# Constant products on TensorE in the expert stages and in the norms of a two-model chain

### Which function is being tuned?

```python
def rms_norm(x, g, eps=1e-6):
    return x * rsqrt(mean(x * x, -1) + eps) * g

def hier_moe(h, w_group, b_group, w_expert, b_expert, w_gate, w_up, w_down):
    g_logits = hf @ w_group + b_group              # 4 groups
    e_logits = (hf @ w_expert + b_expert)[group]   # 8 experts in the group
    top_p, top_j = lax.top_k(softmax(e_logits), 2)
    gates = g_w[:, None] * top_p / sum(top_p)
    for each chosen expert e of a token:           # 32 experts
        hidden = silu(x @ w_gate[e]) * (x @ w_up[e])
        out += gate * (hidden @ w_down[e])
```

### Which lines change?

A helper `warm` multiplies the identity matrix with the first columns of itself and whatever follows it in the table of constants, into a PSUM area that nobody reads before it is overwritten. It is called in three places. In the expert stages three such products of 512 columns stand between the router's products and the wait for VectorE's choice, in the bank that `pos` uses next. In the last round of experts two products of 512 columns follow each of the first three down tiles, in the bank that the round's first `o` product uses, which is taken earlier for it. In `norm_pe`, for all stages but the first, one product (512 columns behind an expert stage, 256 behind another) stands ahead of the wait for the first half, and two of 128 columns stand ahead of the wait for the second half.

```diff
+def warm(K, pe, out):
+    n = out.shape[1]
+    pe.matmul(out, K.par("ident", 0, 128), K.par("ident", 0, n), start=True, stop=True)
...
 def norm_pe(K, pe, st):
...
             if k == 0:
+                if t == 0 and K.stage_before(st):
+                    warm(K, pe, p[0][:, 0:512 if after_moe(K, st) else 256])
+                elif t and K.stage_before(st):
+                    warm(K, pe, p[6][:, 128:256])
+                    warm(K, pe, p[6][:, 384:512])
                 pe.wait_ge(*K.after(f"{st} xv{t}"))
...
 def moe_pe(K, pe, st):
...
     p = bank(K, pe, st + " pos")
+    for _ in range(3):
+        warm(K, pe, p)
     pe.wait_ge(*K.after(st + " chosen"))
...
         ys = [bank(K, pe, f"{st} y{q}{n}") for n in range(2)]
+        if q == NE // 4 - 1:
+            spare = bank(K, pe, f"{st} o{q}00")
         pe.wait_ge(*K.after(f"{st} hT{q} read"))
         for k in range(4):
...
             r.then_inc(*S.up("free " + name, f"{st} y{q}"))
+            if q == NE // 4 - 1 and k < 3:
+                warm(K, pe, spare)
+                warm(K, pe, spare)
         for t in range(2):
             for n in range(2):
                 pe.wait_ge(*K.after(f"{st} y{q}{n} read"))
-                p = bank(K, pe, f"{st} o{q}{n}{t}")
+                p = spare if q == NE // 4 - 1 and t == n == 0 else bank(K, pe, f"{st} o{q}{n}{t}")
```

### What does the profiler show before the change?

The page is one execution under the profiler, slowest core; times in us unless marked ns, Lnnn a source line. Parts: engine busy times, 40 slices in busy tenths (PEclk is TensorE's granted clock), DMA queues, the critical chain, the costliest instruction groups (busy, mean ns, idle before and its releaser), DMA issues.

```text
span 2756.5 us, 37355 instructions
## 1 busy us (share of the span) xinstructions
PE 2308.1 (84%) x16364; PEld 1755.5 (64%) x16364; DVE 1261.5 (46%) x1882; ACT 936.8 (34%) x1350; POOL 2.4 (0%) x8
## 2 busy tenths in 40 slices
PE   8878766666687866666699999999999999989999
PEld 6666322221364421121199998889979999988997
DVE  2575222221393311111156468765545647865554
ACT  3133100000123100000155557745444455764543
POOL 0000000000000000000000000000000000000000
PEclk9998888888897988888899999999999999999999
DMA  6102999999805799999944343444544435344442
GB/s 272 61 1 90 400 428 428 428 427 427 379 16 246 290 428 428 427 428 427 420 155 167 143 167 140 160 172 172 184 168 161 176 126 185 121 153 162 175 184 99
DMA packets 48393, 663.18 MB, mean 241 GB/s; under 512 B 5344, under 2 KB 5600, under 8 KB 7648
## 3 DMA queue, kind: packets, MB, share of 16 engines
q1 hardware_dynamic: 47648, 657.39, 59.3%
q0 software_dynamic: 576, 3.32, 0.3%
HBM read 659.64 MB, written 1.05 MB: 240 GB/s over the span
## 4 chain that ended last, share of the span: by engine, by line
PE 50%; DMA 28%; DVE 11%; ACT 9%; issue 2%; SPq 0%; DVEq 0%; ACTq 0%
DMA ring<-w_dram 28%; PE ps L2345 7%; PE ps L2347 7%; PE ps L2346 7%; ACT r L2322 3%; PE ps L1817 3%; DVE r L2333 3%; PE ps L1230 2%; PE ps L827 2%; PE ps L852 2%; PE ps L3189 1%; PE ps L3187 1%; PE ps L3188 1%; DVE arena L2133 1%; PE ps L2387 1%
## 5 line engine op out<-in xcount | busy, mean ns | idle before, releaser
L2333 DVE TENSOR_TENSOR r<-ring,r 128x1024 fp32r<-128x1024 f32 (+1 forms) x360 | 502.4, 1404 | 383.6 <-ACT r L2322 382.8
L2345 PE MATMUL ps<-r 128*128 128x256 f32 x2112 | 609.7, 289 | 14.4 <-DVE arena L2924 5.7
L2346 PE MATMUL ps<-r 128*128 128x256 f32 x2112 | 599.5, 284 | 0.0
L2347 PE MATMUL ps<-r 128*128 128x256 f32 x2112 | 599.1, 284 | 0.0
L2322 ACT ACTIVATE r<-ring 128x1024 fp32r<-128x1024 f32 (+1 forms) x360 | 425.0, 1198 | 314.9 <-PE ps L2347 161.9
L827 PE MATMUL ps<-ring,arena 128*32 128x512 f32 x1984 | 296.9, 730 | 205.8 <-DMA ring<-w_dram 205.7
L2345 PEld LDWEIGHTS ps<-r 128*128 128x128 f32 x2112 | 406.9, 193 | 22.4 <-issue 6.2
L2346 PEld LDWEIGHTS ps<-r 128*128 128x128 f32 x2112 | 407.4, 193 | 0.2
L2347 PEld LDWEIGHTS ps<-r 128*128 128x128 f32 x2112 | 406.9, 193 | 0.0
L827 PEld LDWEIGHTS ps<-ring,arena 128*32 128x32 f32 x1984 | 62.4, 122 | 430.2 <-DMA ring<-w_dram 217.1
L1029 DVE TENSOR_TENSOR arena<-ps,arena 128x512 f32<-128x512 f32 x16 | 11.1, 692 | 471.0 <-PE ps L827 471.0
(11 more groups left out here) (433 smaller groups left out, 3424.1 us busy)
## 6 DMA issues: line engine op xcount, KB each, us to landing
ring<-w_dram SPq DMA_DIRECT2D x301, 2048.0 KB, 23.6
ring<-w_dram SPq DMA_DIRECT2D x12, 1024.0 KB, 4.9
arena<-w_dram SPq DMA_DIRECT2D x4, 2048.0 KB, 21.8
cst<-w_dram POOLq DMA_DIRECT2D x2, 973.0 KB, 8.2
x<-x_dram SPq DMA_DIRECT2D x1, 1024.0 KB, 6.9
ring<-w_dram SPq DMA_DIRECT2D x2, 512.0 KB, 13.4
out_dram<-x SPq DMA_DIRECT2D x4, 256.0 KB, 2.0
ring<-w_dram SPq DMA_DIRECT2D x1, 768.0 KB, 15.5
```

The source lines that it names most:

```text
L2333: v.tensor_tensor(lo, w, hi.bitcast(F32), SUB).then_inc(*S.up(f"lo {s}", *(["free " + name] if last else [])))
L2345: pe.matmul(out, hi[:, k, :], K.HH[:, k, :], start=k == 0, stop=False)
L2346: pe.matmul(out, hi[:, k, :], K.HL[:, k, :], start=False, stop=False)
L2347: r = pe.matmul(out, lo[:, k, :], K.HH[:, k, :], start=False, stop=k == 7)
```

### How fast was the old version?

| what | value |
|---|---|
| median of 3 timed runs | 2762.21 us (2761.97 to 2765.43) |
| profiled execution, its own time | 2758.31 us |
| profiled execution, span | 2756.5 us |
| mean granted TensorE clock | 0.934 |
| TensorE matmuls busy | 2308.1 us (84%) |
| VectorE / ScalarE busy | 1261.5 us (46%) / 936.8 us (34%) |
| chain that ended last | PE 50%, DMA 28%, DVE 11%, ACT 9%, issue 2% |
| first expert stage, about | 271 to 736 us |
| second expert stage, about | 909 to 1374 us |

### What happened to the run time?

Change in run time: -0.43%.

| what | before | after |
|---|---|---|
| timed runs, median (8 runs each) | 2762.41 us | 2751.07 us |
| lowest to highest | 2759.49 to 2766.25 us | 2748.37 to 2756.06 us |
| ratio, 95% interval | | 0.9957 [0.9946, 0.9968] |
| profiled execution, its own time | 2758.31 us | 2751.42 us |
| profiled execution, span | 2756.5 us | 2749.6 us |

By the ratio the change is worth 11.9 us (8.8 to 14.9), about one and a half times the 7.7 us of the forecast's sum. The median of 2751.07 us lies at the lower end of the forecast's range of 2751 to 2760 us, and 2762.4 us times the ratio is 2750.5 us, just outside it.

The account below looks back on a forecast made before the run. Expert stages were taken as bound by the weight stream, so faster TensorE helps only where it stands still or after its last tile. Routings 4.4 us plus tiles 3.3 us, norms zero: 2762.2 to 2754.5 us; predicted 2754.8 us, range 2751 to 2760.

Parts of the forecast that it names:

- the forecast's sum: Whole kernel: 4.4 us from the routings and 3.3 us from the last tiles, norms zero, 7.7 us of gain.
- a faster gather moves the whole expert stage: Second routing: weight stream stands during the gather (DMA share 0.02), so each microsecond saved ahead of the first gate tile counts.
- The forecast's cap of some 2.6 us on the gain in the first routing: First routing: the weight stream stops only for the last 2.6 us or so, which limits the gain there.
- the clock would fall before the routing products had run, leaving 2.2 us a stage: Routings: products take about 4.3 us, end 1 us late, give back half; warm gather saves about 2.5 us, leaving 2.2 us.
- the 4.4 us of the forecast for both stages: Routings of both expert stages: 2.2 us gained in each, 4.4 us together.
- the last down tile would take 1.9 us instead of 3.6 us in both stages, 3.3 us together: Last down tiles: two warm products per gap keep the clock, saving 1.66 us behind the last landing, 3.3 us both stages.
- the products in the norms would fit into idle time and bring nothing: Norms: products fit into idle time and what follows waits for ScalarE and VectorE; counted as zero.
- the loss of 0.4 us that the forecast feared for each norm: Norms, in the strongest way to no gain: each loses 0.4 us, part of about 6 us cost; slower 0.03.
- The main part of the loss that the forecast named: Routings: products wholly at low clock, 5.1 us, 1.9 us beyond each idle, gather slow; with norms 2765 us; slower 0.03.

### Why was the prediction right in the expert stages and wrong in the norms?

The whole change is 11.9 us faster (8.8 to 14.9), from 2762.4 us; the forecast's sum was 7.7 us, all of it from the two expert stages. The main cause of the gain is the one it named: TensorE's clock no longer falls, or rises sooner, ahead of the first gate tile and at the last weight tile of both expert stages, and these stages lie wholly on the path that sets the end. Between the two traces they shrink by 9.0 us together. A kernel with the routing and last-tile products and none in the norms was 8.8 us faster (5.0 to 12.7), and its expert stages were 7.7 us shorter. What the forecast missed are the norms of the later stages, which it counted as zero and which were worth 3.3 us (0.8 to 5.8) when their products alone were kept.

**That a faster gather moves the whole expert stage** was right. With the routing products the gather took 3.81 us instead of 6.18 us, while the DMA engines still stood in the second routing (share 0.01 in that gather's window). In the changed kernel the last down tile of the second expert stage began 2.2 us sooner after the stage's first router transpose, as did the first gate tile. The forecast's cap of some 2.6 us on the gain in the first routing did not hold: there the last down tile began 3.4 us sooner.

**That the clock would fall before the routing products had run, leaving 2.2 us a stage** was right in five of six routings traced with them. There the three products took 4.52 us (forecast 4.3 us), the position products began about 0.9 us late, and the stretch from the first router transpose to the first gate tile was 15.3 us instead of 17.5 us. In the first routing of the changed kernel the clock stayed up, the products took 2.82 us and the stretch was 14.3 us, a gain of 3.1 to 3.2 us. The forecast's own terms make 2.0 us and not 2.2 us (2.5 us for the gather less half of 1 us for the late start). In the traces the gather gave 2.4 us and began only 0.2 us late, which makes 2.2 us. With the routing products alone the kernel was 3.0 us faster (0.6 to 5.2), which holds the 4.4 us of the forecast for both stages.

**That the last down tile would take 1.9 us instead of 3.6 us in both stages, 3.3 us together,** was right: 1.92 to 1.93 us in every stage traced with the products, and 3.0 us faster (0.6 to 5.8) with them alone. The size is an upper one, though. The last tile sometimes meets the full clock without help: with the routing products alone, both last tiles took 1.92 us.

The Trainium skill, "TensorE: Matmul & The Clock Gate", in the section on how the clock oscillates in real kernels, describes a loop whose waits for weight tiles are about as long as these or longer, and which begins every tile at the low clock. The trace of the kernel before agrees for the last tile (3.58 us behind 2.97 us of idling), but here it is not every tile: in one expert stage without the products, two tiles behind 2.96 and 2.97 us of idling took 1.92 and 3.39 us.

**That the products in the norms would fit into idle time and bring nothing** is the step that failed. It looked at the norm itself, where the forecast argued that what follows waits for ScalarE and VectorE. For the first projection product that is so: in the first hybrid stage it started 6.42 us behind the last product of the expert stage in both kernels, with the clock down in the norm before the change and up after it. What the forecast left out is what comes behind it. When the clock falls during the norm, it stays down for the first projections, and these come back to back with nothing else to wait for: in the last feed-forward stage of the kernel before they took 0.21 us each at the half clock against 0.12 us at the full one, and the time from the stage's first norm transpose to its 37th projection product was 11.27 us instead of 9.37 us. The products in the norms alone made the kernel 3.3 us faster (0.8 to 5.8). The same products with one column each, at the same places, brought nothing that could be measured (ratio 1.0005, 0.9992 to 1.0017), which points to their work and not to the instructions as such.

Nor did the products fit into idle time everywhere. Behind the first expert stage the two products ahead of the second half's wait stood where no wait was left, and the first projection product started 5.17 us behind the last expert product instead of 4.72 us, a loss of 0.45 us. It is small, but it is the loss of 0.4 us that the forecast feared for each norm.

How much of the surplus of 4.2 us over the forecast's sum is the norms' can be told only roughly. The timed runs of the norm products alone say 3.3 us. The whole change was some 3 us faster than the kernel without norm products by their ratios (0.9957 and 0.9968), but these intervals overlap. Between the two traces the starts of the four later stages, up to the 37th projection product, shrank by 3.0 us, but the fall comes and goes: over all traces the two feed-forward stages' starts together average 19.7 us with the full products (three traces) and 21.2 us without any (four), some 1.5 us more. Another 0.9 us of the changed kernel's trace is the first routing, where the clock happened to stay up. The parts timed alone, 3.0, 3.0 and 3.3 us, sum to 9.3 us; the missing 2.6 us to 11.9 us are within the intervals, and whether the parts help each other was not tested.

The main part of the loss that the forecast named, products that run wholly at the low clock with a gather that stays slow, was not met in any trace: the gather behind the products took 3.81 us in all six.

### What carries over to other kernels?

Where TensorE waits ahead of dense work, price the clock by what follows the wait, not by the wait: read the granted clock in windows on through the first matmuls of the next stage and compare the number of matmuls in a window. Products of constants cost nothing where they end inside the wait: in the feed-forward stages the first projection product started 5.5 us behind the last product of the stage before with them, and no sooner without. Where another engine has already delivered, they cost their own time (0.45 us behind the first expert stage), so look in the trace at each place whether there is a wait. Some other wait behind them, left uncovered, can still let the clock fall. And since whether the clock falls in a given gap differs between executions, one pair of traces shows what a gap can cost, not what it costs on average; for that, time each part alone over many runs.

### What was not expected of the hardware?

The fall is not a fixed property of a gap. In one expert stage two tiles came behind idle times of 2.96 and 2.97 us, and only the second met the low clock (1.92 and 3.39 us). The three routing products met the fall five times and escaped it once. The Trainium skill, "TensorE: Matmul & The Clock Gate", in the section on what is actually happening, says that the gate's watching runs freely and does not start with the kernel. What was traced fits that: in a stage that no kernel of this study changed, the end came between 270.6 and 275.8 us, and the timed runs of one kernel spread over 7 to 14 us. The cause of that spread was not isolated here, but it went along with the clock: in the three traces in which the stage ended at 270.6 to 271.2 us the granted clock of its first 262 us was 0.93 on average, and in the other five 0.92.

A full clock can be lost in less than a stage's norm and needs no long stand-still: in the norm of the last feed-forward stage, with the routing and last-tile products alone, TensorE was busy for 1.06 us and then 1.27 us of 2 us while the clock went from 1.00 to 0.50. It is no rule either: in the norm of the second hybrid stage of the kernel before it was busy for 1.10 to 1.26 us of every 2 us, and the clock stayed at 1.00.
